# Cross-attention queries projected from the unnormalised residual, with the RMS factor moved into the softmax's scale

**Profile.** One profiled execution on the slowest core, in us unless ns is written; L12 is line 12 of the kernel. 1 busy time (PEld: TensorE's weight loads), 2 busy tenths in 40 slices (PEclk: granted clock), 3 DMA queues, 4 the chain that ended last, 5 costly groups with the idle time before them and its releaser, 6 DMA issues.

```text
span 1293.7 us, 16707 instructions
## 1 busy us (share of the span) xinstructions
PE 1222.5 (94%) x6770; PEld 640.4 (50%) x6770; DVE 434.7 (34%) x904; ACT 344.7 (27%) x522; POOL 258.5 (20%) x121
## 2 busy tenths in 40 slices
PE   7999999989989999999999999999999999999996
PEld 6999999989943333333333333333333333333332
DVE  6999699453432111112111121111111122111112
ACT  6675597446321111111111111111111111111111
POOL 5998676876400000000000000000000000000000
PEclk9999999999999999999999999999999999999999
DMA  6765444774699999999999999999999999999995
GB/s 234 215 197 184 160 152 142 264 241 131 268 386 428 429 403 429 429 427 429 429 428 429 428 428 429 428 429 428 430 428 428 429 429 428 429 430 428 428 430 216
DMA packets 88459, 463.49 MB, mean 358 GB/s; under 512 B 9378, under 2 KB 62754, under 8 KB 63714
## 3 DMA queue, kind: packets, MB, share of 16 engines
q1 hardware_dynamic: 87986, 461.65, 87.7%
q10 hardware_dynamic: 432, 1.26, 0.3%
HBM read 461.84 MB, written 1.05 MB: 358 GB/s over the span
## 4 chain that ended last, share of the span: by engine, by line
PE 60%; DMA 25%; DVE 11%; ACT 3%; issue 1%; SPq 0%; DVEq 0%; ACTq 0%
PE bank L1013 23%; PE bank L799 18%; DMA after_val<-in_exp_w_up 13%; PE bank L1036 12%; DMA ring<-in_exp_w_up 11%; PE y_ps L976 2%; PE bank L1026 1%; DVE sig L1436 1%; DVE sig L1439 1%; DVE sig L1433 1%; DVE sig L1434 1%; ACT lru_a L730 1%; PE bank L956 1%; PE bank L970 1%; DMA ring<-in_w_in 1%
## 5 line engine op out<-in xcount | busy, mean ns | idle before, releaser
L1013 PE MATMUL bank<-ring,lru_a 128*64 128x512 f32 x1248 | 278.0, 595 | 22.8 <-DMA ring<-in_exp_w_up 19.0
L474 POOL TENSOR_TENSOR w_lo<-ring,w_hi 128x1024 fp32r<-128x1024 f32 x104 | 252.7, 2463 | 86.9 <-ACT w_hi L492 63.0
L1013 PEld LDWEIGHTS bank<-ring,lru_a 128*64 128x64 f32 x1248 | 87.6, 137 | 203.9 <-issue 160.8
L1433 DVE TENSOR_SCALAR sig<-bank 128x512 f32<-128x512 f32 x32 | 22.1, 692 | 476.1 <-PE bank L1013 476.1
L799 PE MATMUL bank<-x_hi,w_hi 128*128 128x256 f32 x576 | 162.1, 281 | 6.9 <-DVE mid_lo L1086 3.5
L799 PE MATMUL bank<-x_hi,w_lo 128*128 128x256 f32 x576 | 160.7, 279 | 0.0
L1036 PE MATMUL bank<-ring,lru_a 128*64 128x512 f32 x656 | 145.9, 595 | 0.0
L738 ACT ACTIVATE sg<-sig 128x512 f32<-128x512 f32 x32 | 20.3, 633 | 469.7 <-DVE sig L1433 469.7
L799 PEld LDWEIGHTS bank<-x_hi,w_hi 128*128 128x128 f32 x576 | 108.3, 188 | 9.1 <-issue 3.7
L799 PEld LDWEIGHTS bank<-x_hi,w_lo 128*128 128x128 f32 x576 | 108.0, 188 | 0.1
L799 PE MATMUL bank<-h_lo,w_hi 128*128 128x256 f32 x384 | 107.7, 280 | 0.0
(11 more groups left out here) (266 smaller groups left out, 1463.0 us busy)
## 6 DMA issues: line engine op xcount, KB each, us to landing
ring<-in_exp_w_up SPq DMA_DIRECT2D x78, 2048.0 KB, 31.8
ring<-in_exp_w_down SPq DMA_DIRECT2D x41, 2048.0 KB, 35.2
after_glu<-in_exp_w_up SPq DMA_DIRECT2D x16, 2048.0 KB, 30.6
after_xT<-in_exp_w_up SPq DMA_DIRECT2D x16, 2048.0 KB, 31.7
after_val<-in_exp_w_up SPq DMA_DIRECT2D x16, 2048.0 KB, 33.2
ring<-in_w_in SPq DMA_DIRECT2D x24, 1024.0 KB, 5.2
after_glu<-in_exp_w_down SPq DMA_DIRECT2D x8, 2048.0 KB, 34.9
after_xT<-in_exp_w_down SPq DMA_DIRECT2D x7, 2048.0 KB, 35.3
```

Source lines behind the costliest of these rows:

```text
L474: pool.tensor_tensor(w_lo[n % PRE_SLOTS][:, ks, :], pre_slot[n % PRE_SLOTS][:, ks, :], w_hi(n)[:, ks, :], ALU.subtract).then_inc(w_lo_read ...
L1013: last = nc.tensor.matmul(dst[CAP * half:CAP * (half + 1), :], xg[:, k % 4, CAP * (k // 4):CAP * (k // 4 + 1)], w[:, 2 * F * row + col + 5 ...
L1433: nc.vector.tensor_scalar(gc, bank_g[:], LIMIT, None, ALU.min).then_inc(gclip_ready, 1)
```

**Starting point.**

| | before |
|---|---|
| time, median of 3 runs | 1297.29 us (1297.09 to 1298.1) |
| profiled execution | time 1295.41 us, span 1293.7 us |
| TensorE busy (PE) | 1222.5 us, 94% |
| VectorE (DVE) / ScalarE (ACT) / GpSimd (POOL) busy | 434.7 / 344.7 / 258.5 us |
| chain that ended last, by engine | PE 60%, DMA 25%, DVE 11%, ACT 3% |
| HBM traffic | 463.49 MB by DMA, mean 358 GB/s over the span |
| GB/s in the slices of 32 us | 264, 241, 131, 268, 386 in slices 8 to 12, then 403 to 430 to the last but one |
| mean granted TensorE clock | 0.997 of full speed |

**Computes.**

```python
# x: the residual after the mixer
h = rms_norm(x, norm_xa_g)                 # x * rsqrt(mean(x*x) + eps) * g
q = (h @ w_q).reshape(B, S, 4, 256)
k, v = split(rms_norm(mem, norm_mem_g) @ w_kv)
s = einsum('bshd,bmhd->bhsm', q, k) * 256 ** -0.5
p = softmax(s, axis=-1)
x = x + einsum('bhsm,bmhd->bshd', p, v).reshape(B, S, D) @ w_o
x = x + moe_ffn(rms_norm(x, norm_ffn_g))   # 32 experts, 12.6 MB of weights each
return rms_norm(x, final_norm_g)
```

**Modification.** The query projection now reads the residual times the gain `norm_xa_g`, without the factor 1/rms of each token. VectorE writes this product into PSUM after each chunk of `wo`, ScalarE copies its high part into a tile of its own, and VectorE subtracts for the low part, chunk by chunk. The sum of squares moves behind `v` 2 and puts tokens on the partitions (two matmuls of one column). Its inverse root, times 256 ** -0.5, becomes the scale of the exponential in the softmax and, negated, the factor of the row maximum. On SyncE the third expert load waits for the last chunk of `q`, since the new low part lies where that load lands. In the expert loop, ScalarE's last job stands behind the loop: it leaves out the copy of gathered tokens for a job that does not exist, and it calls Sqrt, for the sake of its table, between its two copies, where before the call stood behind the loop.

```diff
--- before.py
+++ after.py
@@ -72,7 +72,7 @@
     + [("ln_mean", 0), ("ga", 3), ("gb", 0), ("ln_var", 0), ("gb", 1), ("gb", 2), ("ra1", 0), ("ri1", 0), ("gb", 3)]
     + [(n, i) for i in range(1, 4) for n in ("ra1", "ri1")]
     + [("yb", i) for i in range(4)] + [("v", 0)] + [("ya", i) for i in range(4)]
-    + [("wo", i) for i in range(4)] + [("v", 1), ("sum_x1", 0), ("v", 2)]
+    + [("wo", i) for i in range(4)] + [("v", 1), ("v", 2), ("sum_x1", 0)]
     + [("q", i) for i in range(4)]
     + [("score", h) for h in range(HEADS)] + [("v", 3)]
     + [("probT", 0), ("probT", 1), ("attn", 0), ("probT", 2), ("attn", 1), ("probT", 3), ("attn", 2), ("attn", 3)]
@@ -155,9 +155,14 @@
         swish_lo = x_tile("swish_lo", "cv")
         mem_parts = (lru_hi, lru_lo)
         h1_parts, swish_parts, lru_parts = (x_hi, h1_lo), (swish_hi, swish_lo), (lru_hi, lru_lo)
-        merged_parts, h2_parts, attn_parts = (x_hi, mid_lo), (x_hi, mid_lo), (x_hi, attn_lo)
+        merged_parts, attn_parts = (x_hi, mid_lo), (x_hi, attn_lo)
+
+        h2_hi_tile, h2_lo_tile = x_tile("h2_hi", "lru_u"), x_tile("h2_lo", "glu")
+        h2_parts = (h2_hi_tile, h2_lo_tile)
         sig = sb("sig", [P, 2, 2 * T])
         ssq = sb("ssq", [P, 2, TT])
+
+        q_rms, q_scale = sb("q_rms", [P, TT]), sb("q_scale", [P, 2, TT])
         tok_rms = sb("tok_rms", [P, TT])
         lgT = sig[:, 0, 0:T]
         hot = sig[:, 1, 0:T].rearrange("p (t n e) -> p t n e", t=TT, n=TOP)
@@ -216,7 +221,7 @@
                         two_slots(4), two_slots(6), two_tiles("xT"), two_tiles("val")]
         y_sb = hT[:, :, :].rearrange("p (t k) c -> p t (k c)", t=TT)
         gfin = lru_u[:, 4:8, :].rearrange("p k t -> p (k t)")
-        fin = sb("fin", [P, 3])
+        fin = sb("fin", [P, 4])
 
 
         bank = [ctx.enter_context(nc.psum_tensor(f"bank{i}", [P, 512], F32)) for i in range(NBANK)]
@@ -244,7 +249,7 @@
         logitT_ready = sem("logitT_ready")
         x_sq, m_sq, ln_sq, x1_sq, summed = map(sem, ("x_sq", "m_sq", "ln_sq", "x1_sq", "summed"))
         y_set, xf_ssq, tok_ready = sem("y_set"), sem("xf_ssq"), sem("tok_ready")
-        var_ready, root_ready = sem("var_ready"), sem("root_ready")
+        var_ready, root_ready, q_scaled = sem("var_ready"), sem("root_ready"), sem("q_scaled")
         lam_abs, lam_exp, lam_ready = sem("lam_abs"), sem("lam_exp"), sem("lam_ready")
         h_ready, mem_ready = sem("h_ready"), sem("mem_ready")
         sig_ready, glu_ready, xr_ready, gl_ready, k_ready, v_ready = map(sem, (
@@ -302,7 +307,7 @@
 
 
         read = {("sum_x2", 0): (h_ready, KT), ("sum_m2", 0): (mem_ready, KT), ("ln_mean", 0): (centred, 1),
-                ("ln_var", 0): (ln_ready, 1), ("sum_x1", 0): (h_ready, 2 * KT),
+                ("ln_var", 0): (ln_ready, 1), ("sum_x1", 0): (var_ready, 4),
                 ("logit", 0): (logit_read, 2), ("logitT", 0): (logitT_ready, 1), ("rank", 0): (rank_read, 1)}
         for i in range(4):
             read.update({("cg", i): (sig_ready, i + 1), ("cv", i): (glu_ready, i + 1), ("xr", i): (xr_ready, i + 1),
@@ -399,7 +404,7 @@
                             sp.dma_start(bup_raw[at:at + NE, :].rearrange("e (c n) -> e c n", c=2),
                                          src).then_inc(bup_in, 16)
 
-            sp.wait_ge(mg_done, 4)
+            wait_product(sp, "q", 3)
             sp.wait_ge(bup_ready, 1)
             load_first(2)
             wait_product(sp, "v", 3)
@@ -661,18 +666,17 @@
             split_after("wo", 0)
             for i in range(4):
                 pr = slice(2 * i, 2 * i + 2)
-                a.wait_ge(x1_ready, i + 1)
+                a.wait_ge(h_ready, KT + 2 * i + 2)
+                a.activation(h2_hi_tile[:, pr, :], scan_in[i], ACT.Copy).then_inc(h2_hi, 1)
                 a.activation(lru_a[:, pr, :], xT[:, pr, :], ACT.Square).then_inc(x1_sq, 1)
-                if i == 1:
-                    split_after("wo", 1)
+                if i in (1, 2):
+                    split_after("wo", i)
             a.activation(fin[:, 2:3], ones[:, 0:1], ACT.Sqrt)
-            split_after("wo", 2)
             split_after("wo", 3)
             copy_v(1)
-            root(4, stat("sum_x1"))
             split_after("v", 1)
-            split_x(lru_u, h_ready, h2_hi, start=KT)
-            a.activation(fin[:, 2:3], ones[:, 0:1], ACT.Exp)
+            root(4, q_rms[:])
+            a.activation(fin[:, 3:4], ones[:, 0:1], ACT.Exp)
             copy_v(2)
             split_after("v", 2)
             a.wait_ge(bup_in, 64)
@@ -682,11 +686,12 @@
                 a.activation(qT[:, 2 * i:2 * i + 2, :], pair(ps("q", i)), ACT.Copy).then_inc(q_ready, 1)
                 if i < 3:
                     split_after("q", i)
+            a.wait_ge(q_scaled, 1)
             for h in range(HEADS):
                 a.wait_ge(smax_ready, h + 1)
                 for t in range(TT):
                     a.activation(prob[:, h, t, :], ps("score", h)[:, t * T:(t + 1) * T], ACT.Exp,
-                                 bias=sm[:, 1, h, t:t + 1], scale=HD ** -0.5,
+                                 bias=sm[:, 1, h, t:t + 1], scale=q_scale[:, 0, t:t + 1],
                                  accum_out=sm[:, 2, h, t:t + 1]).then_inc(sexp_ready, 1)
             split_after("q", 3)
             copy_v(3)
@@ -733,16 +738,20 @@
             copy_xg(1)
             a.wait_ge(count_ready, 3)
             jobs = a.value_load(n_i[0:1, 0:1], min_val=NE, max_val=JOBS_MAX)
-            with a.Fori(0, jobs) as j:
+            def finish_job(j, last):
                 a.wait_ge(gclip_ready, j + 1)
                 a.activation(sg, gc, ACT.Sigmoid, scale=SWIGLU_ALPHA).then_inc(sigm_ready, 1)
                 copy_tokens(j + 2)
+                if last:
+                    a.activation(fin[:, 2:3], ones[:, 0:1], ACT.Sqrt)
                 a.wait_ge(chunk_used, JOB_CHUNKS * j + (USED_BASE + JOB_CHUNKS))
                 a.activation(job_out, bank_g[:], ACT.Copy).then_inc(job_out_ready, 1)
-                copy_xg(j + 2)
-
-
-            a.activation(fin[:, 2:3], ones[:, 0:1], ACT.Sqrt)
+                if not last:
+                    copy_xg(j + 2)
+
+            with a.Fori(0, jobs - 1) as j:
+                finish_job(j, False)
+            finish_job(a.snap(jobs - 1), True)
             for t in range(TT):
                 a.wait_ge(y_done, t + 1)
                 a.activation(y_sb[:, t, :], y_ps[:, t, :], ACT.Square, accum_out=fin[:, t:t + 1]).then_inc(ysum_ready, 1)
@@ -852,10 +861,15 @@
             for i in range(4):
                 project_parts("wo", i, merged_parts, arrives=(lambda k: (mg_done, k // 2 + 1)) if i == 0 else None)
             project_v(1)
-            sum_partitions("sum_x1", 3)
             project_v(2)
-            for i in range(4):
-                project_parts("q", i, h2_parts, arrives=(lambda k: (h2_done, k + 1)) if i == 0 else None)
+
+            dst = product_bank("sum_x1")
+            pe.wait_ge(summed, 3)
+            for t in range(TT):
+                last = nc.tensor.matmul(dst[:, t:t + 1], csum[:, t * P:(t + 1) * P], ones[:, 0:1], start=True, stop=True)
+            last.then_inc(product, 1)
+            for i in range(4):
+                project_parts("q", i, h2_parts, arrives=(lambda k: (h2_done, k // 2 + 1)) if i == 0 else None)
             for h in range(HEADS):
                 dst = product_bank("score", h)
                 pe.wait_ge(q_ready, h + 1)
@@ -1287,11 +1301,30 @@
                     if then:
                         then(i)
 
-            residual("wo", x1_ready)
+            def h2_lo(i):
+                lo_part(h2_lo_tile, scan_in[i], h2_hi_tile, slice(2 * i, 2 * i + 2), (h2_hi, i + 1), h2_done)
+
+            def times_gain_x1(i):
+                v.wait_ge(x1_ready, i + 1)
+                for m in range(2):
+                    k = 2 * i + m
+                    nc.vector.tensor_scalar(scan_in[i][:, m, :], xT[:, k, :], par[:, k, P_XA_G:P_XA_G + 1], None,
+                                            ALU.mult).then_inc(h_ready, 1)
+                if i == 3:
+                    h2_lo(2)
+                    h2_lo(3)
+                elif i > 0:
+                    h2_lo(i - 1)
+
+            residual("wo", x1_ready, times_gain_x1)
             sum_tiles(lru_a[:, :, :], x1_sq, 4)
-            variance("sum_x1")
-            inverse_root(4, "sum_x1")
-            rms_parts(lru_u, xT, stat("sum_x1"), P_XA_G, h2_parts, h2_hi, h2_done)
+            wait_product(v, "sum_x1")
+            nc.vector.tensor_scalar(q_rms[:], ps("sum_x1")[:, 0:TT], 1.0 / D, EPS, ALU.mult, ALU.add).then_inc(var_ready, 1)
+            v.wait_ge(root_ready, 4)
+            step(nc.vector.reciprocal(q_rms[:], q_rms[:]))
+            step(nc.vector.tensor_scalar(q_scale[:, 0, :], q_rms[:], HD ** -0.5, None, ALU.mult))
+            nc.vector.tensor_scalar(q_scale[:, 1, :], q_rms[:], -HD ** -0.5, None, ALU.mult).then_inc(q_scaled, 1)
+            v.wait_ge(q_scaled, 1)
             v.wait_ge(bup_hi, 1)
```

(2 more changed lines are left out.)

**After the run.** New time over old: 0.9955, so close to no change.

| | before | after |
|---|---|---|
| time, median (lowest to highest) | 1298.1 us (1297.09 to 1299.34), 5 runs | 1292.7 us (1290.77 to 1294.36), 5 runs |
| ratio | | 0.9955, 95% interval 0.9943 to 0.9966 |
| profiled execution, time and span | 1295.41 and 1293.7 us | 1293.56 and 1291.7 us |
| mean granted clock of the profiled execution | 0.997 | 0.995 |

The kernel became 0.45% faster, 5.4 us by the medians. The two profiled executions are only 2.0 us apart, and the reason for that is a second subject of this study.

A forecast was written before the change was run, and what follows sets the result against it. TensorE was taken to set the pace where the change acts, and weight loads at about 428 GB/s through the experts. Stall 3.5 to 4.2, column sum 0.2 and end 0.9 us summed to 4.6 to 5.3: 1292.4 us, range 1290.8 to 1294.8.

The forecast's parts named there:

- the stall ahead of the query projection: Ahead of q's first chunk: TensorE waits for VectorE's normalised tiles; taking the norm out of this path gains 3.5 to 4.2 us.
- a cheaper column sum: Ahead of q on TensorE: the column sum in place of the 0.45 us matmuls gives perhaps 0.2 us more.
- a table load taken off the last path: Kernel end, ScalarE: the 1.28 us table load holds the first squares until 1285.68 us; moving it gains 0.9 us.
- the norm as a whole: Between wo and q: all four wo chunks, channel sum, reciprocal and eight tiles make TensorE wait 3.5 us in all.
- The rival of 1299 us: During wo or q: added ScalarE and VectorE work, or q's weight split, stalls TensorE 6 us or more; no separate chance given.
- The third expert load: Expert weight stream: this load already stood behind v 3, so its new wait for q costs nothing.
- the release of the experts' loads moves with `q`: Start of the expert stream: TensorE's chunks of o and first job release the loads and move with q; no separate size.
- the distance gained ahead of it is kept to the end: Expert weight stream: loads run one behind the other at about 428 GB/s, so the gain counts only if it starts earlier.

**Why the prediction was right, and what it left out.**

The prediction had 1292.4 us, with 4.6 to 5.3 us of gain: 3.5 to 4.2 us for the stall ahead of the query projection, 0.2 us for a cheaper column sum, and 0.9 us for a table load taken off the last path. Measured were 1292.7 us against 1298.1 us, a ratio of 0.9955 (0.9943 to 0.9966). That the times agree to 0.3 us is in part chance: the forecast started from a median of 1297.29 us (3 executions), the comparison from 1298.1 us (5), and the gain was 5.4 us instead of 4.9.

**The main cause.** Before the change TensorE waited ahead of the first chunk of `q` for VectorE's low parts, and the change ends this stall. From the chunks of `ya` to the end of `q` the trace has 81.33 us before and 76.89 us after, 4.4 us less, the upper end of the forecast (3.7 to 4.4 with the column sum, which itself gave 0.11 us, from 0.45 to 0.34, instead of 0.2). The low parts came late because they ran beside GpSimd's instructions, at up to 2.45 us instead of 0.41, as the next paragraph shows. The part of the change in the query projection alone took 1293.57 us against 1299.47, ratio 0.9956 (0.9943 to 0.997).

**What made the stall.** The prediction put it to the norm as a whole, which needs all of `wo`, a sum, a reciprocal and eight tiles, and took a low part of up to 2.45 us as one cost among these. It was the cost, and only the first three of the eight low parts were that slow. With the normalised tiles written to PSUM instead of SBUF and the norm left where it was, each low part took 0.42 us instead of 2.1 to 2.45, no wait was left ahead of `q`, and the kernel took 1294.49 us against 1298.76 (ratio 0.9966, 0.9954 to 0.9977). In the kernel before, the three slow low parts begin just behind the start of a GpSimd instruction of 2.4 to 2.55 us that makes a low part of weights, and end 0.3 us after it does (at 286.11, 288.61 and 291.12 us; GpSimd's end near 285.8, 288.3 and 290.8); as soon as GpSimd is idle, from 290.84 us on, the same instruction takes 0.41 us. The Trainium skill, "SBUF — State Buffer", section "Who interferes with whom", states that a VectorE instruction with two SBUF inputs contends with a GpSimd instruction that reads SBUF, and one with at most one SBUF input outside the 2-port modes does not. By that rule the low part has to lose one of its two SBUF inputs, and the trace agrees: 0.42 us with one of them in PSUM, with GpSimd as busy as before. The change also moved this product to PSUM, and that alone would have ended the stall; its other half, the factor in the softmax, was not needed for it. Whether that half alone, with the product in SBUF, would have ended the stall too no run shows. What the whole query part gave beyond the product in PSUM is not told apart from nothing: the ratios are 0.9956 (0.9943 to 0.997) and 0.9966 (0.9954 to 0.9977), and `q` ends at 308.21 and 308.68 us.

**The work added earlier.** The rival of 1299 us, that the gains, copies and low parts during `wo` or the weights' split behind the root would stall TensorE, did not come. The low parts were done at 277.1 us, 8.8 us ahead of `q`, and TensorE had no wait there. The third expert load, which the change makes wait for the last chunk of `q`, lost nothing by that, as forecast: it was issued at 321.82 us, 3.98 us earlier than before (325.80), still behind the last load of `o`'s weights.

**The end.** The table load fell into an idle stretch of ScalarE, and the first squares came 2.02 us after the copy of the last job's output started instead of 2.85: 0.83 us, forecast 0.9, as the first four of the last eight matmuls took 1.15 us and not half of 1.99. The change in ScalarE's last job alone has 1298.27 against 1299.47 us, ratio 0.9996 (0.9985 to 1.0008), too wide to show 0.8 us, so this term rests on the traces.

**What was left out: TensorE's clock.** The sum took each matmul at full clock. The traces have two stretches in which the granted clock falls to 0.5 (1.2 of 2.4 GHz), each in or behind waits of TensorE:

- in and behind the stall ahead of `q`, in two of the three profiles that have the stall as it was: the 180 matmuls behind the last wait took 23.86 and 24.41 us instead of 21.46, and the stretch from `ya` to the end of `q` 2.8 us more (84.1 instead of 81.3 us). In none of the four profiles without the stall did it come.
- behind the waits in the routing, where both kernels have it, at different lengths: 3.4 us in the profiled execution before and 10.2 us in that after, so that of 3.98 us in hand ahead of the routing 1.47 us were left behind the first expert's first matmuls. The prediction's step that the release of the experts' loads moves with `q` holds for the order of the program, and not in full for each execution.

The first term makes the gain larger, the second can take from it: the two profiled executions, of which the one before had no fall ahead of `q`, are 2.0 us apart, the medians 5.4. With useless matmuls in the routing's waits the clock stayed full there in both kernels, and they took 1296.55 us (without the change) and 1289.97 us (with it) against 1299.47 for the kernel before; the 6.3 us that the second was ahead at the end of `q` were still 6.3 us at the first load of the stream that waits for a used place. So part of the good agreement of 1292.4 with 1292.7 us is luck: the sum held neither term, and how far they cancel in the medians was not measured. The first fall came in at least about a third of the executions: the mean granted clock was 0.993 or less in 14 of 38 executions of the kernel before, in none of 18 without the stall, and the one profile with both falls has 0.992. What it is worth in the median stays open: the run with useless matmuls in the stall itself had ten of its fifteen misplaced, which cost 2.2 us, and gave 1299.27 against 1298.76 us (none of its 11 executions had 0.993 or less).

**The stream of weights.** That the distance gained ahead of it is kept to the end was right. From the first load that waits for a used place (1.47 us earlier) to the last load on the chain (1231.62 against 1232.85 us, 1.23 earlier) only 0.24 us were lost over 850 us at the 428 GB/s that the slices of both profiles show.

**What to carry to other kernels.**

When an elementwise instruction takes five times its usual time, look at what GpSimd does in the same microseconds before restructuring the algorithm: moving one operand to PSUM gave 4.3 us here, and what the larger change gave beyond it lies within the intervals. A wait of TensorE can cost twice, by itself and by matmuls at half clock behind it (here in some executions), and where it cannot be removed a few useless matmuls in it can pay (2.9 us here). When the profiles of two kernels whose medians are 5 us apart differ by only 2 us, compare the granted clock in short windows before explaining the rest.

**What the runs showed of the hardware.**

- TensorE's clock also fell in a stretch that was no single long wait: in the kernel before with useless matmuls only in the routing, waits of 0.5, 1.5 and 1.5 us with 12 matmuls between them, and TensorE busy for 0.97 of the 2 us ahead of the fall. In another profile of the same instructions, with the same three waits, it stayed at 1.00.
- An instruction on 128x2 elements, `q_scale`, with one input in SBUF took 2.25 us while GpSimd was in an instruction, and its twin right behind took 0.17 us once that had ended. The Trainium skill, "SBUF — State Buffer", section "Who interferes with whom", counts `tensor_scalar` among those that can enter a 2-port mode and then contend with GpSimd; the trace agrees with a contention, and which mode the instruction ran in no trace here shows.
- The table load took 1.28 us in every row. The Trainium skill, "ScalarE: Activation LUTs", section "What ACT_TABLE_LOAD costs", has about 1283 ns for it, and the trace agrees.
